# Earlier starts of three attention pipelines, and a state-space skip term moved from TensorE to GpSimd

### Which function is being tuned?

```python
# layer A (two of them): attention and a two-way state-space mixer side by side
q, k, v, z, xbc_raw, dt_raw = split(rms_norm(x) @ w_in)
attn_out = blocked_gqa(rope(rms_norm(q)), rope(rms_norm(k)), v)     # 8 heads of 64, full softmax
xs, bm, cm = split(silu(conv5(xbc_raw)))
y = ssd_chunked(xs, dt_fwd, ...) + flip(ssd_chunked(flip(xs), dt_bwd, ...))
y = y + xs * d_skip[:, None]                                       # the skip term
y = rms_norm_per_group(y * silu(z)) * norm_w
x = x + concat([attn_out, y]) @ w_out
x = x + (silu(rms_norm(x) @ w_gate) * (rms_norm(x) @ w_up)) @ w_down
# layer B (two of them): windowed attention with a sink, then differential attention
ya = windowed_gqa_sink(qa, ka, va, sink)                           # 8 heads, window of 128
p  = softmax(q_b @ k_b.T)                                          # 4 heads x 2 parts
yb = rmsnorm((p[0] - lam * p[1]) @ v_b)
x  = x + concat([ya, yb]) @ w_out
# ... then a gated feed-forward as above, with a convolution of width 3 on the gate
```

### Which lines change?

In both kinds of layer the second step of attention scores, the transposes and the copies at the start of the pipeline stand in another order (in A the scores of step 1 go ahead of the last projection, the first transposes come one step earlier, and the fourth query turn goes behind them; in B the first transposes come one step earlier). In B the first step of differential scores, with its maximum and exponentials, stands inside the last steps of the windowed attention. In A the last rope tile of VectorE is cut in two and set between convolution taps. In the mixer the exponents stand half a step earlier, with a third bank for one of them. The skip term is no matmul any more: GpSimd multiplies `x` by `d_skip`, for the middle chunks adds the backward part to it (VectorE did that), and VectorE adds the result to `y`; three of four `out_rows` of the second half stand behind the last `y_products`.

```diff
@@ ScalarE, layer A @@
                 probs, pts = pair_tiles(A, "a_p"), pair_tiles(A, "a_pt")
-                for i in range(20):
-                    if i == 1:
-                        for m in (4, 5):
-                            turned_hi(m)
+                pair_exp(lay, 0, 0, 512, probs)
+                pair_exp(lay, 0, 1, 512, probs)
+                pair_exp(lay, 1, 0, 512, probs)
+                pair_exp(lay, 1, 1, 512, probs)
+                turned_hi(4)
+                pair_copy(lay, 0, 512, pts)
+                turned_hi(5)
+                for i in range(2, 20):
...
@@ ScalarE, layer B, in the loop of the windowed attention @@
+                    if i == 18:
+                        diff_exp(0, 0)
+                        diff_exp(0, 1)
...
@@ VectorE, layer A @@
                 conv_start(5)
-                rope_a(3)
                 conv_taps(4)
                 conv_start(6)
+                last_tile = products_a(3)
                 conv_taps(5)
                 conv_start(7)
+                finish_a(3, last_tile)
...
@@ VectorE, carried(c) @@
                     last.then_inc(yi_free, 1)
                     dve.drain()
-                    if 1 <= c < 3:
-                        nc.vector.tensor_tensor(y, y, sq[1][:, :], ALU.add)
-                        dve.drain()
...
@@ VectorE, take_y(c) @@
                     dve.wait_ge(ym_done, 8 * lay + 2 * c + 2)
-                    nc.vector.tensor_tensor(y, y, bank[Y_BANKS[c % 2]][:, :], ALU.add).then_inc(y_taken, 1)
+                    nc.vector.tensor_tensor(y, y, bank[Y_BANKS[c % 2]][:, :], ALU.add)
+                    dve.drain()
+                    dve.wait_ge(xc_ready, 4 * lay + c + 1)
+                    nc.vector.tensor_tensor(y, y, A_XD[c % 2], ALU.add).then_inc(y_taken, 1)
                     dve.drain()
...
-                    if 1 <= c < 3 and v == 1:
-                        skip_operand(c + 1)
...
@@ GpSimd, layer A @@
+                def skip_product(c):
+
+                    if c >= 2:
+                        pool.wait_ge(y_taken, 4 * lay + c - 1)
+                    nc.gpsimd.tensor_tensor(A_XD[c % 2].rearrange("p (h d) -> p h d", d=HD), A["a_x"][:, c, :].rearrange("p (h d) -> p h d", d=HD),
+                                            par_a[:, lay, A_DSKIP:A_DSKIP + 8].unsqueeze(2).to_broadcast([P, 8, HD]), ALU.mult)
+                    pool.drain()
+
+                def skip_sum(c):
+
+                    if 1 <= c < 3:
+                        pool.wait_ge(yi_free, 4 * lay + c + 1)
+                        nc.gpsimd.tensor_tensor(A_XD[c % 2], A_XD[c % 2], sq[1][:, :], ALU.add)
+                        pool.drain()
+                    pool.drain().then_inc(xc_ready, 1)
+
+                skip_product(0)
+                skip_sum(0)
+                skip_product(1)
                 for w in range(8):
                     both_sides(w)
+                    if w == 4:
+                        skip_sum(1)
+                        skip_product(2)
+                    if w == 6:
+                        skip_sum(2)
+                        skip_product(3)
+                        skip_sum(3)
                     if w in (5, 7):
                         group_factors(lay, (w - 5) // 2)
...
@@ TensorE, layer A, first_scores @@
                     pair_scores(lay, 0, False, query_rows, key_rows, False)
+                    open_bank(0, g0 + 10)
+                    open_bank(1, g0 + 10)
+                    pair_scores(lay, 1, False, query_rows, key_rows, False)
...
@@ TensorE, pair_attention @@
-                    if 2 <= i < 18:
-                        u = i - 2
+                    if i in turn_step:
+                        u = turn_step.index(i)
...
-                               {1: second_scores, 2: third_scores, 3: fourth_scores, 17: last_but_one, 18: last}, {})
+                               {1: first_turns, 2: third_scores, 3: fourth_scores, 17: last_but_one, 18: last}, {1: turn_last_query},
+                               [1, 2] + list(range(4, 18)))
+                exponents(2)
                 pe.wait_ge(r_taken, 4 * lay + 4)
                 states(0, 0)
                 states(0, 1)
-                skip_term(0)
                 for w in range(8):
                     c, v = divmod(w, 2)
                     if w < 7:
-                        exponents(2 * w + 2)
                         exponents(2 * w + 3)
+                    if w < 6:
+                        exponents(2 * w + 4)
...
-                    if v == 0 and c >= 1:
-                        skip_term(c)
...
-                    if w >= 6:
+                    if w == 6:
                         pe.wait_ge(sm_ready, 4 * lay + 4)
-                        out_rows(1, 2 * w - 12)
-                        out_rows(1, 2 * w - 11)
+                        out_rows(1, 0)
                     y_products(w)
+                for k in range(1, 4):
+                    out_rows(1, k)
...
-                                7: turn_first_key, 10: turn_second_key, 11: lambda: turn_diff(6), 14: turn_last_key})
@@ TensorE, layer B, the call of pair_attention @@
+                                7: turn_first_key, 10: turn_second_key, 11: lambda: turn_diff(6), 14: turn_last_key, 17: lambda: diff_scores(0)},
+                               [1] + list(range(3, 18)))
...
+def exponent_bank(u):
+
+    return 0 if u == 2 else E_BANKS[u % 2 if u < 2 else (u - 3) % 2]
```

More of the change, by code:

```diff
@@ L641, in decay @@
                         act.wait_ge(m_ready, 8 * lay + w - 1)
-                    nc.scalar.activation(A[f"a_e{w % 2}{d}"][:, :], bank[E_BANKS[u % 2]][:, :], ACT.Exp).then_inc(dec_ready, 1)
+                    nc.scalar.activation(A[f"a_e{w % 2}{d}"][:, :], bank[exponent_bank(u)][:, :], ACT.Exp).then_inc(dec_ready, 1)
                 def take_scores(c):
@@ L687, in _ @@
                         pair_exp(lay, i, 0, 512, probs)
-                    if 2 <= i < 18:
+                    if 3 <= i < 18:
                         pair_copy(lay, i - 2, 512, pts)
@@ L750, in _ @@
                     turned_hi(m)
-                for half in range(2):
-                    evict_pair(g0 + 7, half, lambda t: B["b_vb"][:, t, :])
+                evict_pair(g0 + 7, 0, lambda t: B["b_vb"][:, t, :])
                 probs, pts = pair_tiles(B, "b_p"), pair_tiles(B, "b_pt")
[L755 to L769, removed]
                 def diff_exp(i, c):
@@ L778, in diff_exp @@
                                          bias=neg_max[:, n:n + 1], accum_out=denom[:, n:n + 1]).then_inc(de_done, 1)
+                for par_ in range(2):
+                    pair_exp(lay, 0, par_, window(0)[1] * P + 1, probs)
+                evict_pair(g0 + 7, 1, lambda t: B["b_vb"][:, t, :])
+                pair_copy(lay, 0, window(0)[1] * P, pts)
+                for i in range(1, 20):
+                    if i in (4, 5, 8, 9):
+                        split_half(g0 + IN_B + i // 8, i % 2)
+                    if i - 1 in TURN_STEPS:
+                        turned_hi(6 + TURN_STEPS.index(i - 1))
+                    if i < 16:
+                        pair_exp(lay, i, 0, window(i // 4)[1] * P + 1, probs)
+                    if 3 <= i < 18:
+                        pair_copy(lay, i - 2, window((i - 2) // 4)[1] * P, pts)
+                    if i < 16:
+                        pair_exp(lay, i, 1, window(i // 4)[1] * P + 1, probs)
+                    if i >= 5 and i % 4 == 1:
+                        factors_copy(lay, (i - 5) // 4, B["b_r"])
+                    if i == 18:
+                        diff_exp(0, 0)
+                        diff_exp(0, 1)
+                    if i >= 7 and i % 4 == 3:
+                        out_hi(lay, (i - 7) // 4, B["b_on"], B["b_ot_hi"])
                 def diff_copy(u):
@@ L795, in _ @@
                 for i in range(20):
-                    if i < 16:
+                    if 1 <= i < 16:
                         diff_exp(i, 0)
@@ L898, in rope, with rope_products @@
             def rope(count, t, H, col, sqs, m1, pieces, table, axes):
+                rope_finish(count, t, H, col, sqs, m1, rope_products(t, sqs, m1, pieces, table, axes))
+            def rope_products(t, sqs, m1, pieces, table, axes):
                 e = HD // axes // 2
@@ L918, in rope, with rope_finish @@
                                                     ALU.mult)
+                return parts
+            def rope_finish(count, t, H, col, sqs, m1, parts):
                 dve.drain()
@@ L1057, in rope_a, with products_a, finish_a @@
                         rope_stat(8 * lay + 4 + n + 1, n, 10, 0, A["a_squares"])
-                    rope(4 * lay + t, t, 10, 0, A["a_sqs"], A["a_m1"],
-                         [(A["a_q"][:, t, :], 8, 0, [A["a_q"][:, t, :]]),
-                          (A["a_k"][:, t, :], 2, 1, [A["a_kdup"][:, t, 0:P], A["a_kdup"][:, t, P:P + HD]])], A["a_table"], 2)
+                    finish_a(t, products_a(t))
+                def products_a(t):
```

(63 more changed lines are left out.)

15 lines of the change are left out of this document (1 added, 14 removed).

### What does the profiler show before the change?

One profiled execution on the slowest core, in us unless ns is written; L12 is line 12 of the kernel. 1 busy time (PEld: TensorE's weight loads), 2 busy tenths in 40 slices (PEclk: granted clock), 3 DMA queues, 4 the chain that ended last, 5 costly groups with the idle time before them and its releaser, 6 DMA issues.

```text
span 2439.3 us, 30895 instructions
## 1 busy us (share of the span) xinstructions
PE 2389.9 (98%) x12492; PEld 1970.8 (81%) x12492; DVE 1427.6 (59%) x1950; ACT 934.6 (38%) x1468; POOL 274.7 (11%) x199
## 2 busy tenths in 40 slices
PE   8999999999999999999999999999999999999999
PEld 7777888888877788888887778888888777888887
DVE  6876444445587644343567766555466776645554
ACT  5574322223446532222444752222234475322222
POOL 2013100001200300000232410000012212000000
PEclk9999999999999999999999999999999999999999
DMA  5110222223211122222221112222232111222222
GB/s 188 69 36 28 94 104 88 102 90 118 88 70 36 35 89 101 104 89 101 104 88 69 36 35 94 96 104 93 97 108 99 53 36 53 87 104 87 104 91 99
DMA packets 31101, 205.32 MB, mean 84 GB/s; under 512 B 3440, under 2 KB 3568, under 8 KB 7408
## 3 DMA queue, kind: packets, MB, share of 16 engines
q1 hardware_dynamic: 30960, 203.35, 23.4%
HBM read 201.24 MB, written 2.10 MB: 83 GB/s over the span
## 4 chain that ended last, share of the span: by engine, by line
PE 89%; DVE 7%; ACT 1%; issue 1%; DVEq 1%; ACTq 0%; POOL 0%; DMA 0%; SPq 0%
PE bank L1656 26%; PE bank L1658 26%; PE bank L1657 26%; PE bank L1778 2%; PE bank L1839 2%; PE bank L1815 2%; DVE a_conv L1077 1%; DVE neg_max L1450 1%; PE bank L1761 1%; DVE b_p L1462 1%; PE bank L1826 1%; PE bank L2061 0%; PE bank L2259 0%; PE bank L2078 0%; PE bank L2235 0%
## 5 line engine op out<-in xcount | busy, mean ns | idle before, releaser
L818 DVE TENSOR_TENSOR w_lo<-w_raw,w_hi 128x2048 fp32r<-128x2048 f32 (+1 forms) x180 | 411.2, 2284 | 392.3 <-ACT w_hi L341 391.8
L1656 PE MATMUL bank<-h_ffn_hi,w_hi 128*128 128x512 f32 x1408 | 548.6, 390 | 0.0
L1658 PE MATMUL bank<-h_ffn_hi,w_lo 128*128 128x512 f32 x1408 | 547.8, 389 | 0.0
L1657 PE MATMUL bank<-h_ffn_lo,w_hi 128*128 128x512 f32 x1408 | 547.7, 389 | 0.0
L341 ACT ACTIVATE w_hi<-w_raw 128x2048 fp32r<-128x2048 f32 (+1 forms) x180 | 340.9, 1894 | 462.6 <-PE bank L1658 433.8
L1658 PEld LDWEIGHTS bank<-h_ffn_hi,w_lo 128*128 128x128 f32 x1408 | 264.3, 188 | 55.3
L1657 PEld LDWEIGHTS bank<-h_ffn_lo,w_hi 128*128 128x128 f32 x1408 | 264.3, 188 | 54.7
L1656 PEld LDWEIGHTS bank<-h_ffn_hi,w_hi 128*128 128x128 f32 x1408 | 264.3, 188 | 54.4
L1656 PE MATMUL bank<-act_hi,w_hi 128*128 128x512 f32 x704 | 273.9, 389 | 0.0
L1657 PE MATMUL bank<-act_lo,w_hi 128*128 128x512 f32 x704 | 273.9, 389 | 0.0
L1658 PE MATMUL bank<-act_hi,w_lo 128*128 128x512 f32 x704 | 273.9, 389 | 0.0
(11 more groups left out here) (325 smaller groups left out, 3413.5 us busy)
## 6 DMA issues: line engine op xcount, KB each, us to landing
w_raw<-weights SPq DMA_DIRECT2D x184, 1024.0 KB, 4.8
w_raw<-weights SPq DMA_DIRECT2D x4, 544.0 KB, 3.8
w_raw<-weights SPq DMA_DIRECT2D x8, 256.0 KB, 6.2
residual<-x_in SPq DMA_DIRECT2D x8, 256.0 KB, 6.2
x_out<-residual SPq DMA_DIRECT2D x8, 256.0 KB, 2.0
cst<-consts SPq DMA_DIRECT2D x1, 966.0 KB, 9.3
par_b<-params_b SPq DMA_DIRECT2D x1, 627.0 KB, 10.2
par_a<-params_a SPq DMA_DIRECT2D x1, 244.0 KB, 2.6
```

The costliest lines, as they stand in the source:

```text
L818: nc.vector.tensor_tensor(w_lo[s][:, cols], w_raw[s][:, cols], w_hi[s][:, cols].bitcast(F32), ALU.subtract).then_inc(w_ready, 1)
L1656: mm(out, ahi, bhi, start=start, stop=False)
L1657: mm(out, ahi, blo, start=False, stop=False)
L1658: return mm(out, alo, bhi, start=False, stop=stop)
```

### How fast was the old version?

| what | value |
|---|---|
| time, median of 3 runs | 2444.28 us (2441.65 to 2444.98) |
| profiled execution, its time | 2441.04 us |
| its span in the profile | 2439.3 us, 30895 instructions |
| TensorE matmul (PE) busy | 2389.9 us, 98% |
| VectorE (DVE) busy | 1427.6 us, 59% |
| ScalarE (ACT) busy | 934.6 us, 38% |
| GpSimd (POOL) busy | 274.7 us, 11% |
| chain that ended last | PE 89%, DVE 7%, ACT 1%, issue 1% |
| skip term on TensorE | 16 matmuls, 8.2 us busy |

### What was predicted before the run?

TensorE was taken to set the time, its matmuls busy for 2389.9 of 2439.3 us. Savings of 6.6 (differential start), 1.6 (transposes) and 1.6 us (mixer net) gave 9.8, rounded to 9.3: 2435 us, between 2429 and 2444.

### What happened to the run time?

Change in run time: +0.97%.

The changed kernel takes 2466.16 us (median of 4 runs, 2461.82 to 2467.70); the kernel before, beside it on the same chip, 2442.97 us. The ratio is 1.0097 with a 95% interval of 1.0083 to 1.0111: 23 us slower. The profiled execution has a span of 2463.9 us. TensorE is busy for 2396.8 us, 6.9 us more than before, although it executes 16 instructions fewer, and its mean granted clock is 0.991 where it was 0.999.

What follows compares the result with a forecast made beforehand.

Steps and rivals of the forecast that it cites:

- An exponent made ahead of the states lets ScalarE copy the first states sooner, 1.6 us.: Mixer of the A layers: TensorE's wait for the first states goes, 1.6 us of the at most 9.6 us saved there.
- Eight pairs of identity products of about 1.0 us leave TensorE, 8 us, and the work put on GpSimd and VectorE pays 8 us back.: Mixer, both layers: identity matmuls leave TensorE, later sums and additions pay back 8 us; the mixer nets 1.6 us.
- GpSimd delays a mixer by 1 to 2 us, twice in a layer.: Between the last two mixer steps: GpSimd's sum and product precede the next sum of sides, at 1.30 us an operation.
- A wait costs its own length.: Unstated assumption throughout: TensorE's waits enter the sum at their own length, with no term for a lower clock.
- The differential start saves 6.6 us.: Layer B, first differential step inside windowed attention: 4.4 us for first exponentials and two first weight waits of 1.1 us vanish.
- the first waits for the combined weights: Differential attention in layer B: two first waits of TensorE, 1.1 us each, counted as gone within the 6.6 us.
- The earlier transposes of attention in A save 1.6 us.: Attention in layer A: TensorE's 1.6 us of waiting there for an exponential is saved.
- The way to the slower side that the prediction named: GpSimd delays two mixers a layer by 3.9 us, 15.6 in all; ramps give nothing: 2450 us; slower had chance 0.10.

### Why was the prediction wrong?

The prediction said 2435 us, between 2429 and 2444, and faster; it measured 2466.16 us, slower by 0.97%.

The main cause is the mixer of the A layers, which lost 21.7 us in the two layers, by two costs of nearly equal size: the early exponents make TensorE wait for ScalarE, and the skip work on GpSimd delays the mixers of VectorE that TensorE waits for. With the decay exponents alone put back in their old places the kernel took 2453.62 us, with the skip term alone put back on TensorE and VectorE 2452.87 us, with both 2442.80 us, a ratio of 1.0004 (0.9994 to 1.0013) to the kernel before.

- *An exponent made ahead of the states lets ScalarE copy the first states sooner, 1.6 us.* That happened: the wait for the states is gone from the trace. The step that failed is that only this first one of the moved exponents was weighed, and the later ones were put at nothing. The even ones of them also come earlier in TensorE's stream, each by a whole step, and with two banks such an exponent can need an exponential that ScalarE has not made yet. In each layer two of them did. TensorE executes in order, so the output rows and the y products behind them stand still too: 17.4 us in four waits, and still 10.5 us with the skip term back, which shortens the second wait of each layer. With the skip term back and the early exponents kept, the mixers still took 11.6 us longer than before; moving the gate's Silu with the load ahead of it to an earlier, idle place of ScalarE took 9.4 us of these back.
- *Eight pairs of identity products of about 1.0 us leave TensorE, 8 us, and the work put on GpSimd and VectorE pays 8 us back.* The products left, 6.9 us by their starts in the trace. But with the exponents back and the skip term on GpSimd, the mixers took 11.3 us longer, so that about 18 us were paid back instead of 8: this is the second step that failed, a term sized at less than half. TensorE waited 10.0 us for VectorE's mixers, which is not among the waits before; by windows and busy times about 9 us of the 18 are added waiting and 9 us the lower clock behind it, an estimate.
- *GpSimd delays a mixer by 1 to 2 us, twice in a layer.* The mechanism and the size of this part were about right: with the skip term on GpSimd and the exponents back it is 6.5 instead of 4.6 us from mixer 4 to 5 and 6.6 instead of 4.5 from 6 to 7 in the first layer. Putting the skip products behind the sums of sides brought these steps to 5.3 us and made the mixers 6.0 us shorter in the trace; in the medians 3.0 us, with overlapping intervals.
- *A wait costs its own length.* This was assumed throughout without being said. Behind the long waits the granted clock fell, and over the two mixers TensorE was busy for 95.24 instead of 90.53 us with about 6.9 us of products less: some 11.6 us by the lower clock, an estimate.
- *The differential start saves 6.6 us.* It did not: the two stages took 6.0 us longer. The wait for the first exponentials did shrink, from 4.4 to 2.8 us. But the first waits for the combined weights, counted at 1.1 us each, were 0.5 us in the trace before, and the waits for these weights grew from 11.2 to 13.9 us: the first exponentials went ahead of ScalarE's part of the last output block, and through it VectorE's second maximum came 2.1 us later against the first. With the start put back alone the stages were 3.6 us shorter, 2.9 us of it waiting; the other 2.4 us stayed, at a lower clock. The median fell by 3.7 us, which the intervals do not separate from nothing.
- *The earlier transposes of attention in A save 1.6 us.* The ramps became 2.3 us shorter. The stretches ahead of them became 2.6 us shorter, for which the prediction had no term; 1.2 us of it are in the first layer, where kernels with the same program up to that point differ by up to 1.5 us. No run undoes these parts alone.

The way to the slower side that the prediction named, GpSimd's operations delaying the mixers, was real, with 2450 us for its time. It is one of the two costs, and the kernel with only the exponents put back, at 2453.62 us, shows it. That the two times are close is partly luck: the delayed mixers came about 2 us late and not 3.9, and the lower clock, which the prediction did not have, made up for it by the estimate above.

### What carries over to other kernels?

Before an instruction is moved ahead in an engine's stream, look up what frees the buffer that it writes: if that release comes from another engine's stream, everything behind the moved instruction now waits for it, and a slack of several microseconds becomes a wait of the bottleneck. An operation taken off the busiest engine pays only while that engine paces the stage; the chain through the engine that gets it is to be followed step by step, with what stands behind it in that engine's order. Where two parts of a change act in one stage, undo each alone and both together: the four times say at once whether the costs add up.

### What did the runs show of the hardware?

TensorE's granted clock was 1.00 in both mixers before the change, with waits of at most 1.72 us in them, and 1.00 with waits of 1.5 and 1.6 us when the skip term was back and the gate's Silu stood earlier. Behind the six waits of 2.3 to 5.0 us in the mixers after the change it fell to 0.5, the lower of its two levels (1.2 of 2.4 GHz), and plain 128x512 products then started 0.43 us apart instead of 0.23. With the exponents early and the skip term back, TensorE's busy time in the mixers was 95.45 instead of 90.53 us with the same products, so the clock made some 4.9 of the 11.6 us, an estimate. The length of the wait alone does not decide: in the first differential stage the clock stayed at 1.00 behind a wait of 2.21 us before the change, and fell behind a wait of the same length and in the same place when the differential start was put back. After the change it fell there behind waits of 1.4 and 2.6 us. The Trainium skill, "TensorE: Matmul & The Clock Gate", section "What's actually happening", says that the clock has these two levels and follows how busy the engine has been; the traces agree, with stretches at 1.00 and at 0.50.

Where the lower clock comes is not the same from kernel to kernel in stages whose program is the same. The ramp of the first B layer is one program in the changed kernel and in all its variants: it took 34.0 us at 1.00 after the change, 35.0 us with exponents and skip term back, with some 4 us at the lower level, and 36.6 us with the skip term back and Silu earlier, with some 7 us at it. That moves the total by microseconds that no edit made. That is why the readings above rest on windows of the stage that was changed, beside the totals.
